# Stage boundaries without POOL's drain: blocks and barriers that meet by semaphores alone

## The chip, the core and the metric

The kernel runs on one core of a Trainium2 chip. The metric is the device time of one execution in microseconds (us), as the median of several runs. Five engines work side by side, each with a queue of its own: PE (matrix products), DVE (vector), ACT (scalar), POOL (GpSimd) and SP (here it only starts transfers). They meet only through semaphores. Transfers that SP or ACT start go through the hardware queue of the page; those that POOL starts go through the queue that the page calls software_dynamic, and are called software transfers below.

## What is computed

Two layers of a transformer over 512 latent tokens and 256 context tokens, width 1024, batch 1. Each layer is a mixer (layer 0: latent attention and windowed attention; layer 1: differential attention) and a mixture of experts. Cut to what matters here:

```python
for layer in range(2):
    a_lat = modulate(rmsnorm(h_lat, g_mix[layer]), sh_ml, sc_ml)
    y_lat, y_ctx = even_mixer(...) if layer % 2 == 0 else odd_mixer(...)
    h_lat = h_lat + gt_ml * y_lat
    f_lat = modulate(rmsnorm(h_lat, g_ffn[layer]), sh_fl, sc_fl)
    # top 8 of 64 experts a token, one shared expert
    y = moe_ffn(f, *moe_args)
    h_lat = h_lat + gt_fl * y
return rmsnorm(h_lat, g_final)
```

## The kernel before, in words

The program is written engine by engine, with all waits written out. It is a row of eight stages. Each stage is one `nc.Block()`, in which each engine gets its own list of work, and is followed by one call of `end_stage`. The stages, with the line of their `nc.Block()`, which is the line that the profile gives to a block's end: the front (L292: modulation and the projections of layer 0), the attention of layer 0 (L783), the output projection and routing of a layer (L1029, run twice), the mixture of experts of a layer (L1386, run twice), the mixer of layer 1 (L2074) and the last sum and norm (L1911). In order they end at L292, L783, L1029, L1386, L2074, L1029, L1386, L1911.

What stands between two stages is the same each time:

- The block's end. Each engine runs a DRAIN. PE, ACT, DVE and SP report to a semaphore with their DRAIN and wait for a release. POOL collects: behind its own DRAIN it waits until the four have reported, and releases them.
- `end_stage`, L173: POOL alone runs another DRAIN, which names the range of the stage's semaphores, and then an EVENT_SEMAPHORE_RANGE_CLEAR of that range.
- `end_stage`, L175: a second meeting of all engines, built as the first, with a DRAIN on each engine, POOL's too.

```python
            nc.clear_and_free_semaphores(held)
            held.clear()
            nc.all_engine_barrier()
```

POOL's work within the stages: in the front four memsets and the software transfers of L358 to L365 (eight of `B_gains`, one each of `B_gq` and `B_gkv`, four of `h`); in L783 a memset and two copies; in L1029 additions (L1210, L1212); in a mixture of experts, above all, the gather of the token rows of each group of 128 slots (`rows_in`, L1448) and the scatter of each group's result (`rows_out`, L1453), all as indirect software transfers; in L2074 six software transfers of `mod_d` (L2357, L2359) and, at the end, one multiplication (L2363); in L1911 nothing. At the end of its list in a mixture of experts POOL waits until its last scatters have landed:

```python
                        for j in range(2):
                            pool.wait_ge(s_sc[j], 16 * ((NGR - j + 1) // 2))
```

The next stage reads what was scattered (`y_d`), and SP starts those loads when the barrier is passed (L2093 in L2074's stage, L1916 in the last).

Of the kernel before, what the change touches and what calls it, by code (L numbers as in the profile page):

```python
# [156 lines left out]
def build(nc, a, out):  # L157
    with ExitStack() as whole:
# [12 lines left out]
        def end_stage():  # L171

            nc.clear_and_free_semaphores(held)  # L173
            held.clear()
            nc.all_engine_barrier()  # L175

        def dram(name, shape, dt=F32):
            return nc.dram_tensor(name, shape, dt, kind="Internal").ap()
# [44 lines left out]
        def stage_front(t_, wq0):  # L223
# [5 lines left out]
            with ExitStack() as ctx:  # L229
# [59 lines left out]
                use = {u: n for n, u in enumerate(uses)}  # L289
                call = {u: n for n, u in enumerate(calls)}  # L290

                with nc.Block() as block:  # L292
                    @block.sync
                    def _(sp):
                        def rows(t):
# [405 lines left out]
        def stage_attend0(t_, o, fT, ahead):  # L701
# [45 lines left out]
            with ExitStack() as ctx:  # L747
# [32 lines left out]
                    first = (n + 1) // 2  # L780
                    return (0, b) if b < first else (1, b - first)

                with nc.Block() as block:  # L783
                    @block.sync
                    def _(sp):
                        sp.dma_start(sink[:], a["wa_sink"][0:1, :].to_broadcast([P, 8])).then_inc(s_sink, 16)
# [189 lines left out]
        def stage_out(l, nt, o, fT, lg, sel, su, w_out_in, gain_in, ahead):  # L976
# [5 lines left out]
            with ExitStack() as ctx:  # L982
# [43 lines left out]
                        uses.append(("F", t - 1))  # L1026
                use = {u: n for n, u in enumerate(uses)}

                with nc.Block() as block:  # L1029
                    @block.sync  # L1030
                    def _(sp):

# [247 lines left out]
        def stage_moe(l, nt, fT, lg, sel, su, o, raw):  # L1280
# [11 lines left out]
            with ExitStack() as ctx:  # L1292
# [90 lines left out]

                    return eng.value_load(ctl_i[0:1, NCTL:NCTL + 1], min_val=1, max_val=plan.extras)

                with nc.Block() as block:  # L1386
                    @block.sync
                    def _(sp):
                        sp.dma_start(wd, kview(a["ws_down"][l])).then_inc(s_wd_, 16)
# [500 lines left out]
        def stage_last():  # L1890
# [4 lines left out]
            with ExitStack() as ctx:  # L1895
# [12 lines left out]
                s_v, s_pe, s_h, s_rt, s_out0, s_acc = S("v"), S("pe"), S("h"), S("rt"), S("o"), S("acc")  # L1908
                s_out, s_act, s_dve = [S("out0"), S("out1")], S("act"), S("dve")
                rows_of = y_d[1].rearrange("(t p k) d -> t p k d", p=P, k=TOPK)  # L1910
                with nc.Block() as block:  # L1911
                    @block.sync
                    def _(sp):
                        for t in range(NL):
# [63 lines left out]
        def stage_mix1(o, raw):  # L1978
# [3 lines left out]
            with ExitStack() as ctx:  # L1982
# [88 lines left out]

                steps = [(u, of_step(u)) for u in range(UNITS + 1)]

                with nc.Block() as block:  # L2074
                    @block.sync
                    def _(sp):
                        def weights(hd, pieces=range(WS)):
# [408 lines left out]
        with ExitStack() as right:  # L2486
            with ExitStack() as att:
                t_ = dict(qmT=sb(att, "qmT", [MQ, MH, NT * P]), kmT=sb(att, "kmT", [MQ, MH, NT * P]),
                          vM=sb(att, "vM", [P, NT, MH * MV]), qsT=sb(att, "qsT", [P, SH // 2, NT * P]),
                          ksT=sb(att, "ksT", [P, NT * P]), vS=sb(att, "vS", [P, NT, SKV * SD]))  # L2490
                stage_front(t_, wq0)
                end_stage()
                fT, lg, sel = routing(right, 0, NT, "right")
                o = sb(right, "o", [P, NT, D], side="right")
                ahead = [nc.alloc_semaphore(f"w_out{k}") for k in range(KD - 2)]
                stage_attend0(t_, o, fT, ahead)
                end_stage()
            su = sb(right, "su", [P, 2, SUS, FF], side="right")[:]
            stage_out(0, NT, o, fT, lg, sel, su, a["wa_out"][0], None, ahead)
            end_stage()  # L2500
            across = ExitStack()
            raw = sb(across, "raw", [P, 2 * KD * DC])
            stage_moe(0, NT, fT, lg, sel, su, o, raw)
            end_stage()
        with ExitStack() as right:
            o = sb(right, "o1", [P, NT, D], side="right")
            stage_mix1(o, raw)
            end_stage()
            across.close()
            with ExitStack() as left:  # L2510
                fT, lg, sel = routing(left, 1, NL, "left")
                su = h[:, NL:NT].rearrange("p t d -> p (t d)").rearrange("p (c u f) -> p c u f", c=2, u=NL)
                stage_out(1, NL, o, fT, lg, sel, su, a["wc_out"][0], a["gc_sub"][0], [])
                end_stage()
                stage_moe(1, NL, fT, lg, sel, su, o, None)
                end_stage()
        stage_last()
        end_stage()

# [22 lines left out]
```

## Time and profile before

| | us |
|---|---|
| median of 3 runs | 2668.22 (2666.01 to 2672.07) |
| the profiled execution's own time | 2665.35 |
| its span, first to last instruction | 2663.6 |

The mean granted TensorE clock over the span is 0.949 of full speed. The span is 1.75 us shorter than the execution's time; the rest lies before the first and behind the last instruction. In the profile an engine's name with a q (POOLq) is its sequencer: waits, branches, DRAINs and started transfers stand there and are not counted as busy time, so a DRAIN shows only in the views that list a line's instructions.

### The profile page before, as it was taken

To read this page: it belongs to the slowest core of one execution; us is meant where nothing else is said; L and a number is where in the kernel's file an instruction comes from. 1 tells how busy PE (TensorE), PEld (TensorE's weight loads), DVE (VectorE), ACT (ScalarE), POOL (GpSimd) and SP (SyncE) were. 2 spreads that over 40 slices of the span, in tenths; PEclk is the share of its full clock that TensorE was granted. 3 is DMA by queue.
4 is the path that set the end of the run, shared out by engine and by line. 5 is a ranking of instruction groups with operands and counts; after the bars stand their busy time and mean duration, and the time that the engine had idled before them with its cause. 6 is when DMAs were issued, how large, how long until landed. Compare 5 with 4: busy or idle time off the path is not lost. (4 is left out here: it accounts for less than half of the span.)

```text
span 2663.6 us, 34023 instructions
## 1 busy us (share of the span) xinstructions
PE 2346.1 (88%) x13438; PEld 1248.2 (47%) x13438; DVE 833.9 (31%) x1715; ACT 656.2 (25%) x1413; POOL 279.3 (10%) x260
## 2 busy tenths in 40 slices
PE   7999999898899999999992889997879988898864
PEld 3544555575544333333330868885744333333322
DVE  2332556526511010010104946555561000000005
ACT  1111444421011121211112444444301111111111
POOL 1000000031011111111110000000211111111100
PEclk9999999998999999999996989998979999999987
DMA  8565200212479999999984611100356999999967
GB/s 325 193 233 193 80 1 1 84 63 101 190 295 359 368 385 407 391 361 376 380 306 181 243 36 37 48 13 11 137 219 259 420 405 415 420 415 401 410 250 300
DMA packets 122205, 646.55 MB, mean 243 GB/s; under 512 B 18648, under 2 KB 29912, under 8 KB 60352
## 3 DMA queue, kind: packets, MB, share of 16 engines
q1 hardware_dynamic: 92512, 556.21, 53.7%
q0 software_dynamic: 29248, 87.12, 8.4%
q8 instruction: 108, 1.77, 0.3%
q10 hardware_dynamic: 288, 1.05, 0.1%
q14 instruction: 49, 0.40, 0.0%
HBM read 604.38 MB, written 57.75 MB: 249 GB/s over the span
## 5 line engine op out<-in xcount | busy, mean ns | idle before, releaser
L1578 PE MATMUL E_psG<-E_gu,E_xT 128*32 128x512 f32 (+2 forms) x2576 | 530.5, 614 | 45.8 <-DMA E_gu<-in_we_up_dram 27.3
L1872 DVE TENSOR_TENSOR E_hh<-E_sil,E_psG 128x256 f32<-128x256 f32 x96 | 40.5, 422 | 1094.0 <-ACT E_sil L1711 1094.0
L1578 PE MATMUL E_psG<-o,E_xT 128*32 128x512 f32 (+2 forms) x912 | 275.3, 613 | 20.3 <-DMA E_gu<-in_we_up_dram 20.3
L1578 PEld LDWEIGHTS E_psG<-E_gu,E_xT 128*32 128x32 f32 (+2 forms) x2576 | 158.6, 122 | 266.1 <-issue 259.9
L1592 PE MATMUL E_psY<-E_dn,E_hT 128*32 128x512 f32 (+1 forms) x1288 | 261.8, 596 | 1.5 <-ACT E_hT L1714 1.5
L1711 ACT ACTIVATE E_sil<-E_psG 128x256 f32<-128x256 f32 x96 | 37.0, 385 | 669.7 <-PE E_psG L1578 669.7
L1453 POOL DMA_INDIRECT y_d<-E_yb,E_sca x94 | 94.5, 1006 | 995.9 <-ACT E_yb L1717 980.1
L1717 ACT ACTIVATE E_yb<-E_psY,E_wgt 128x1024 f32<-128x1024 f32 x96 | 107.1, 1116 | 289.3 <-PE E_psY L1592 289.3
L1578 PE MATMUL E_psG<-raw,E_xT 128*32 128x512 f32 (+2 forms) x464 | 148.4, 594 | 1.2 <-DVE E_xT L1869 1.2
L1578 PE MATMUL E_psG<-fT,E_xT 128*32 128x512 f32 (+2 forms) x496 | 148.4, 594 | 0.5 <-ACT E_xT L1708 0.5
L1592 PE MATMUL E_psY<-o,E_hT 128*32 128x512 f32 (+2 forms) x456 | 134.4, 596 | 0.0
L1571 PEld LDWEIGHTS E_psX<-cst,E_tmp 128*128 128x128 f32 x768 | 94.2, 193 | 73.3 <-issue 73.3
L150 PE MATMUL I_psC<-I_w_hi,I_aT_hi 128*128 128x384 f32 (+1 forms) x336 | 111.2, 331 | 16.0 <-DVE I_aT_lo L2257 12.4
L654 PE MATMUL B_psC<-w_in,B_aT 128*128 128x288 f32 (+3 forms) x384 | 122.0, 472 | 2.0 <-ACT B_aT L398 2.0
L1578 PEld LDWEIGHTS E_psG<-o,E_xT 128*32 128x32 f32 (+2 forms) x912 | 75.1, 122 | 100.2 <-issue 98.8
L1592 PEld LDWEIGHTS E_psY<-E_dn,E_hT 128*32 128x32 f32 (+1 forms) x1288 | 71.3, 119 | 97.8 <-issue 90.8
L1571 PE MATMUL E_psX<-cst,E_tmp 128*128 128x128 f32 x768 | 109.2, 285 | 0.0
L152 PE MATMUL I_psC<-I_w_hi,I_aT_lo 128*128 128x384 f32 (+1 forms) x336 | 107.4, 320 | 0.0
L151 PE MATMUL I_psC<-I_w_lo,I_aT_hi 128*128 128x384 f32 (+1 forms) x336 | 107.3, 319 | 0.0
L1448 POOL DMA_INDIRECT E_tmp<-f_d,E_gat x94 | 95.3, 1014 | 37.3 <-issue 36.2
L942 ACT ACTIVATE C_prob<-C_psS,C_nmax 128x768 f32<-128x768 f32 (+3 forms) x96 | 67.8, 707 | 120.7 <-DVE C_nmax L880 62.9
L654 PEld LDWEIGHTS B_psC<-w_in,B_aT 128*128 128x128 f32 x384 | 72.1, 192 | 45.1 <-issue 23.1
(396 smaller groups left out, 3656.0 us busy)
## 6 DMA issues: line engine op xcount, KB each, us to landing
E_gu<-in_we_gate_dram SPq DMA_DIRECT2D x78, 1024.0 KB, 4.8
E_gu<-in_we_up_dram SPq DMA_DIRECT2D x78, 1024.0 KB, 6.8
E_dn<-in_we_down_dram SPq DMA_DIRECT2D x78, 1024.0 KB
h<-in_w_ada_dram SPq DMA_DIRECT2D x40, 1024.0 KB, 4.8
o<-in_we_gate_dram SPq DMA_DIRECT2D x26, 1024.0 KB
o<-in_we_up_dram SPq DMA_DIRECT2D x26, 1024.0 KB
o<-in_we_down_dram SPq DMA_DIRECT2D x26, 1024.0 KB
I_ring<-y_d SPq DMA_DIRECT2D x24, 1024.0 KB, 7.0
```

The lines of the kernel that those rows point to most:

```text
L150: nc.tensor.matmul(acc, xh, wh, start=(start and i == 0), stop=False)
L151: nc.tensor.matmul(acc, xh, wl, start=False, stop=False)
L152: ins = nc.tensor.matmul(acc, xl, wh, start=False, stop=(stop and i == n - 1))
L654: ins = nc.tensor.matmul(acc[:, 0:n], aT[:, k], w_in[:, k, c0:c0 + n], start=(k == 0), stop=(k == KD - 1))
L942: nc.scalar.activation(prob[:, i % 3, 0:len(ks) * P], psS[:, i % 2, c0:512 + CTX], ACT.Exp, bias=nmax[:, Q, u:u + 1], accum_out=ssum[:, Q, ...
L1448: pool.indirect_dma_start(xb[:, j], None, f_d[l][0:nt * P], bass.IndirectOffsetOnAxis(ap=index.bitcast(U32), axis=0), bounds_check=nt * P ...
L1453: pool.indirect_dma_start(y_d[l], bass.IndirectOffsetOnAxis(ap=index.bitcast(U32), axis=0), yb[:, j], None, bounds_check=nt * P * TOPK - 1 ...
L1571: ins = nc.tensor.transpose(psX[:, k // 4, k % 4], x[:, k], ident)
L1578: ins = nc.tensor.matmul(psG[c:c + n, 0].rearrange("p (v f) -> p v f", v=2), xT[:, k, c:c + n], slots[s][0][:, :, k], start=(k == 0), stop ...
L1592: ins = nc.tensor.matmul(psY[c:c + w, n], hT[:, j, k, c:c + w], slots[s][1][:, k, n * 512:(n + 1) * 512], start=(k == 0), stop=(k == KF - 1))
L1717: nc.scalar.activation(yb[:, j].rearrange("p (b n) -> p b n", b=2), psY[:], ACT.Copy, scale=wgt[:, i]).then_inc(done, 1)
L1872: V.tensor_tensor(hh[:], sil[:], psG[:, 0, FF:2 * FF], ALU.mult).then_inc(done, 1)
```

## The change

All six `nc.Block()` in the source (L292, L783, L1029, L1386, L1911, L2074) become `nc.Block(no_gpsimd_drain=True)`, and the barrier in `end_stage` becomes `nc.all_engine_barrier(sem_only=True)`.

```diff
             nc.clear_and_free_semaphores(held)
             held.clear()
-            nc.all_engine_barrier()
+            nc.all_engine_barrier(sem_only=True)
...
-                with nc.Block() as block:
+                with nc.Block(no_gpsimd_drain=True) as block:
```

In the built program each of the eight stage ends then reads so:

- POOL: two DRAINs are gone, that of the block's end and that of L175. POOL's DRAIN of L173, the one that names the range of semaphores, stays with its range clear; it stands between the two meetings, as before. In the built program it is the same kind of instruction as the other two, with that range added.
- PE, ACT, DVE and SP: the block's end still has its DRAIN, but the report to the semaphore is an instruction of its own behind it. The DRAIN of L175 is replaced by a plain semaphore instruction.

Before the change POOL has 25 DRAINs in the program, after it 9; the other engines 17 and 9. No computing instruction and no transfer is added, removed or moved on any engine.

## Rows read from the trace of the kernel before

**Rows 1.** The page: the span, and each engine's busy time, share and instructions.
```profile
span 2663.6 us, 34023 instructions
PE 2346.1 (88%) x13438; PEld 1248.2 (47%) x13438; DVE 833.9 (31%) x1715; ACT 656.2 (25%) x1413; POOL 279.3 (10%) x260
```

**Rows 2.** L1386 (layer 0): instruction, count, ns min/median/max, first and last start us.
```profile
L1386 ACTq DRAIN  x1: 1146/1146/1146, 1409.3 to 1409.3; - x1
L1386 POOLq COMPARE_BRANCH  x1: 33/33/33, 1414.5 to 1414.5; - x1
L1386 POOLq DRAIN  x1: 9397/9397/9397, 1414.9 to 1414.9; - x1
L1386 SPq EVENT_SEMAPHORE  x1: 17/17/17, 1424.5 to 1424.5; - x1
```

**Rows 3.** The same view of L1386's second run (layer 1).
```profile
L1386 ACTq DRAIN  x1: 1146/1146/1146, 2588.5 to 2588.5; - x1
...
L1386 POOLq DRAIN  x1: 6677/6677/6677, 2593.8 to 2593.8; - x1
```

**Rows 4.** Instructions in order of time, where the next stages start: start, us, what.
```profile
1425.45 1.29 SPq L2093 DMA_DIRECT2D I_ring<-y_d  x3
...
2601.62 1.85 SPq L1916 DMA_DIRECT2D H_rows<-y_d  x4
```

**Rows 5.** Stretches A:B: length, busy us (count) by engine, PEclk, DMA share, GB/s.
```profile
1414.50:1424.40 9.90, 0.00 (x0) 0.00 (x0) 0.00 (x0) 0.00 (x0) 0.00 (x0) 0.50 0.00 1
...
2593.70:2600.60 6.90, 0.00 (x0) 0.00 (x0) 0.00 (x0) 0.00 (x0) 0.00 (x0) 0.50 0.00 0
```

**Rows 6.** L1448 and L1453, by layer: register moves, one before each indirect transfer.
```profile
L1448 POOLq MOVE  x57: 29/29/43, 721.5 to 1358.9; - x57
...
L1453 POOLq MOVE  x56: 29/29/38, 750.1 to 1410.4; - x56
...
L1448 POOLq MOVE  x41: 29/29/38, 2003.4 to 2517.6; - x41
...
L1453 POOLq MOVE  x40: 29/29/29, 2032.1 to 2589.7; - x40
```

**Rows 7.** L292: the DRAINs of POOL and SP at the front's end.
```profile
L292 POOLq DRAIN  x1: 1201/1201/1201, 124.2 to 124.2; - x1
...
L292 SPq DRAIN  x1: 7/7/7, 267.2 to 267.2; - x1
```

**Rows 8.** POOL's groups by line: first and last of the front's six groups of transfers.
```profile
L358 POOL DMA_DIRECT2D B_gains<-in_g_mix_dram x4 | 2.3, 585 | 0.3 <-POOL B_gains L354 0.3
...
L365 POOL DMA_DIRECT2D h<-in_ctx_dram x2 | 1.1, 530 | 68.6 <-DVE B_an L446 68.6
```

**Rows 9.** L2074 and L1029: DRAINs.
```profile
L2074 POOLq DRAIN  x1: 3529/3529/3529, 1854.7 to 1854.7; - x1
L2074 DVEq DRAIN  x1: 5208/5208/5208, 1854.7 to 1854.7; - x1
...
L1029 POOLq DRAIN  x2: 2496/2502/2507, 598.0 to 1917.0; - x2
```

**Rows 10.** POOL in order of time: the last work before these DRAINs.
```profile
598.01 2.39 POOL L1212 TENSOR_TENSOR D_f<-D_f,D_fadd 128x1024 f32<-128x1024 f32 x1 [3.11 <-DVE D_f L1197]
...
1428.12 1.10 POOL L2359 DMA_DIRECT2D o<-mod_d  x2
1854.72 2.93 POOL L2363 TENSOR_TENSOR o<-o,I_ost 128x1024 f32<-128x1024 f32 x1 [425.51 <-DVE I_ost L2347]
```

**Rows 11.** L173 and L175 over all eight stage ends: POOL's sequencer.
```profile
L173 POOLq DRAIN  x8: 93/113/172, 267.4 to 2663.0; - x8
L173 POOLq EVENT_SEMAPHORE_RANGE_CLEAR  x8: 135/231/399, 267.6 to 2663.1; - x8
...
L175 POOLq DRAIN  x8: 34/34/46, 267.9 to 2663.3; - x8
```

More of the change, by code:

```diff
@@ L781, in place @@
                     return (0, b) if b < first else (1, b - first)
-                with nc.Block() as block:
+                with nc.Block(no_gpsimd_drain=True) as block:
                     @block.sync
@@ L1027, in stage_out @@
                 use = {u: n for n, u in enumerate(uses)}
-                with nc.Block() as block:
+                with nc.Block(no_gpsimd_drain=True) as block:
                     @block.sync
@@ L1384, in extras_of @@
                     return eng.value_load(ctl_i[0:1, NCTL:NCTL + 1], min_val=1, max_val=plan.extras)
-                with nc.Block() as block:
+                with nc.Block(no_gpsimd_drain=True) as block:
                     @block.sync
@@ L1910, in stage_last @@
                 rows_of = y_d[1].rearrange("(t p k) d -> t p k d", p=P, k=TOPK)
-                with nc.Block() as block:
+                with nc.Block(no_gpsimd_drain=True) as block:
                     @block.sync
@@ L2072, in stage_mix1 @@
                 steps = [(u, of_step(u)) for u in range(UNITS + 1)]
-                with nc.Block() as block:
+                with nc.Block(no_gpsimd_drain=True) as block:
                     @block.sync
```

## The prediction

> **What bounds the kernel now.** I read the page first: PE is busy for 88% of the span, POOL for 10% [rows 1]. So most of this kernel is PE's, and a change at eight stage ends can only move the few microseconds in which no engine works. For those I read the lines of the blocks' ends one by one, since DRAINs show nowhere else.
>
> In layer 0's mixture of experts ACT is the last of the other engines: its DRAIN ends at 1409.3 + 1.1 = 1410.4. POOL waits until 1414.5 for its last scatters to land, and then its DRAIN runs from 1414.9 for 9.397 us. SP passes the barrier at 1424.5 [rows 2]. Layer 1 is the same in small: ACT is done at 2589.7, POOL's DRAIN runs from 2593.8 for 6.677 us [rows 3]. The next stages start with loads of what was scattered, at 1425.45 and 2601.62 [rows 4], so all of this time is on the path. In these two stretches no engine works, and the DMA engines move 1 and 0 GB/s [rows 5]. The DRAIN therefore does not wait for data that is still on its way.
>
> What does it do? Its length follows the number of software transfers since POOL's DRAIN before. The register moves count them: 57 + 56 = 113 in layer 0, 41 + 40 = 81 in layer 1 [rows 6]. 9397 / 113 = 83.2 ns, 6677 / 81 = 82.4 ns. The front's DRAIN takes 1201 ns for 14 transfers (six groups of 4, 4, 1, 1, 2 and 2), 85.8 ns each [rows 7, 8]. In L2074 the DRAIN also covers POOL's last multiplication: that ends at 1854.72 + 2.93 = 1857.65, the DRAIN at 1854.7 + 3.53 = 1858.2, and the 0.5 to 0.6 us between them stand for six transfers, some 80 to 100 ns each [rows 9, 10]. In L1029 there are no software transfers, and there the DRAIN ends with the work: 598.0 + 2.496 = 600.5 against 598.01 + 2.39 = 600.4 [rows 9, 10]. So the price is about 84 ns a software transfer, whatever its size, beyond the end of POOL's work. Nothing of it is worked off in the background: the mixture of experts has 690 us between its first and last transfer [rows 6] and is charged for all 113 at the end.
>
> **The change part by part.**
>
> *The block's DRAIN on POOL.* Two of the eight stand on the path, with 9.4 + 6.7 = 16.1 us. The others are covered: the front's runs at 124.2, and SP comes last at 267.2 [rows 7]; L2074's ends at 1858.2, and DVE's runs to 1854.7 + 5.2 = 1859.9 [rows 9]. L1029's DRAINs start at 598.0 and 1917.0 and end with POOL's own work.
>
> The question is whether the 84 ns go with the DRAIN or stay behind. One POOL DRAIN stays at each end, that of L173, and it comes next after the removed one. Its rows, 93 to 172 ns [rows 11], do not decide this: in each of its eight executions a DRAIN had just done the work. The bounds are therefore nothing (it keeps its 0.1 to 0.2 us) and the full 84 ns a transfer. I take the full price. The nearest rows are the four DRAINs with transfers before them, which all pay it; the one that stays is the same kind of instruction; and the work is not done by waiting. Then:
>
> - Mixture of experts: the 9.4 and 6.7 us move from L1386 to L173. The other engines pass the first meeting early and wait in the second. Gain 0.
> - Front: 14 transfers are now paid at 267, where SP's arrival no longer covers them: 14 x 85.8 ns = +1.2 us.
> - L2074: 6 transfers, paid at 1860 behind DVE's DRAIN: +0.5 us.
> - L783, L1029 and L1911 have no software transfers: 0. POOL's computing there ended long before.
>
> The Trainium skill bears on this in "PSUM — Partial Sum Buffer", section "Engine vs sequencer instructions": a drain waits until its engine is entirely idle. By that rule the DRAIN that stays inherits what the removed one waited for, and the sum is the one above. The trace shows more than the rule says, namely a price a transfer while nothing runs.
>
> *POOL's DRAIN of L175.* All other engines wait for POOL here. The bar is 34 to 46 ns [rows 11]. It saves at least 0.03 us and, with as much again for fetching it, some 0.07 us, eight times: -0.6 us (-0.3 to -0.8).
>
> *The other engines.* The report now stands behind the DRAIN as an instruction of its own. It counts only where such an engine comes last, six ends of eight. Semaphore instructions show as bars of 17 ns [rows 2]; between nothing and 0.1 us I take 0.05, six times: +0.3 us. At L175 they wait for POOL anyway: 0.
>
> Sum: +1.2 + 0.5 - 0.6 + 0.3 = +1.4 us. The profiled execution took 2665.35 us, 2.87 under the median; its forecast is 2666.8, and that of the median 2668.2 + 1.4 = 2669.6 us. What a measurement of this kernel tells from no change is 0.2%, 5.3 us.
>
> **The rivals.**
>
> *The price goes with the DRAIN (27%).* The DRAIN of L173 names a range, and its bar goes from 93 to 172 ns [rows 11]; it may be handled another way than a plain one and charge nothing for transfers. Then -9.4 - 6.7 - 0.6 + 0.3 = -16.4 us: 2651.8 us. All of it would arrive, since the loads behind it wait for the barrier alone [rows 4]. Against it stands that no DRAIN with transfers before it is cheap in this trace. The Trainium skill has a rule that leads here: "VectorE: DVE Perf Modes", section "The DRAIN you can't avoid", tells of DRAINs on all engines that take a constant 12 ns or so. The trace does not bear it out for POOL, whose DRAINs run from 34 to 9397 ns; it adds nothing to the chance.
>
> *The price is put off to the end (5%).* L173 charges nothing, but POOL's queue must be settled before the execution ends: 113 + 81 + 14 + 6 = 214 transfers at 83 ns, 17.8 us behind the span. -16.4 + 17.8 = +1.4 us: 2669.6 us in all, with a span that is 16 us shorter. The 1.75 us that now lie around the span leave no room for a hint either way.
>
> *Slower: the DRAIN that stays pays more (6%).* It does something for each semaphore of its range, so its price a transfer may be higher than the plain one's. With nothing to settle the plain DRAIN takes 34 ns and this one at least 93 [rows 11]. At that ratio a transfer would cost 84 x 93 / 34 = 230 ns, 214 of them 49.2 us in place of the 16.1 on the path: 2668.2 + 49.2 - 16.1 - 0.3 = 2701 us. It decides from (16.1 + 0.3 + 5.3) / 214 = 101 ns a transfer; the four rows lie at 82 to 100, and the more exact ones below 86.
>
> **How the numbers follow.** The forecast has 62%. The likeliest time is 2669.6 us; by its bounds and the spread of the three runs (2666 to 2672) its own range is 2665 to 2674. The rival that gains holds 27% around 2651.8. To leave out no more than 2 in 10 the range must take it in: 2649 to 2674. Faster is the first rival, 0.27. Same is the forecast and the price put off, 0.67. Slower is 0.06.
>
> **What the changed profile would show.** If I am right, the bars of L173's DRAIN become about 1.3, 9.5, 0.6 and 6.8 us at the front, L1386, L2074 and L1386 again, while the other four stay near 0.1; ACT, PE and DVE pass the first meeting at about 1415.0 and 2594.0 and the second at about the old times. If the first rival is right, those bars stay under 0.2 us, and the loads of `y_d` start some 9 us earlier, then some 16. If the price is put off, the span falls and the execution's time does not. A bar of L173 over 11.5 us behind 113 transfers would speak for the slower case. What would make me wrong most simply is that the DRAIN with a range is another instruction in what it does, not only in what it names.

## The result and the profile after

| | before | after |
|---|---|---|
| median of 7 runs, us | 2666.01 (2656.14 to 2672.07) | 2645.84 (2638.95 to 2650.56) |
| the profiled execution's own time, us | 2665.35 | 2645.84 |
| its span, us | 2663.6 | 2644.0 |

The ratio is 0.9936 with a 95% interval of 0.9919 to 0.9954: 17.1 us less (12.3 to 21.6) on the median of before. The forecast was no change, 2669.6 us; the measured time lies below the range as well. What came is the first rival, that the price goes with the DRAIN, which had stated -16.4 us.

The lines of L1386's first end in the trace after (instruction, count, ns min/median/max, first and last start us):

```profile
L1386 ACTq DRAIN  x1: 1144/1144/1144, 1404.1 to 1404.1; - x1
L1386 POOLq COMPARE_BRANCH  x1: 33/33/33, 1409.3 to 1409.3; - x1
L1386 SPq EVENT_SEMAPHORE  x1: 17/17/17, 1409.6 to 1409.6; - x1
```

They answer to [rows 2]. POOL's wait for the last scatters ends at 1409.3 and SP passes the first meeting at 1409.6, where it took from 1414.5 to 1424.5 before. The line of POOL's DRAIN is gone. The question was whether it comes back one step later, at L173, whose lines over all eight ends are these:

```profile
L173 POOLq DRAIN  x8: 88/102/158, 268.5 to 2643.5; - x8
L173 POOLq EVENT_SEMAPHORE_RANGE_CLEAR  x8: 134/232/398, 268.7 to 2643.6; - x8
```

It does not: the longest is 158 ns, where I had 9.5 us, and none differs by more than some 20 ns from [rows 11]. The next stages' loads start accordingly (in order of time: start us, us, what):

```profile
1410.44 1.84 SPq L2093 DMA_DIRECT2D I_ring<-y_d  x3
...
2582.10 1.28 SPq L1916 DMA_DIRECT2D H_rows<-y_d  x3
```

POOL's wait ends at its branch; the line for both layers, first and last start, is this before, and below it after:

```profile
L1386 POOLq COMPARE_BRANCH  x2: 33/33/33, 1414.5 to 2593.7; - x2
```
```profile
L1386 POOLq COMPARE_BRANCH  x2: 33/36/38, 1409.3 to 2580.9; - x2
```

From the end of that wait to the loads it was 1425.45 - 1414.5 = 10.95 us and 2601.62 - 2593.7 = 7.9 us [rows 4]. After, it is 1410.44 - 1409.3 = 1.1 us and 2582.10 - 2580.9 = 1.2 us. That is 9.8 + 6.7 = 16.5 us less. The spans of the two profiles differ by 19.6 us. The other 3 us lie within stages, where the two profiles differ both ways. The largest piece is layer 0's L1029 stage: from L783's end to its own it takes 117.8 us in the profile of before and 114.2 in that of after, and 114 to 120 in those of the experiments, whether or not they have POOL's DRAINs. L2074's stage goes the other way, from 435.3 to 437.6 us.

### The profile page after: what moved, and what is told of

Its sections match the earlier page's. It is cut to its first block and busy times, and to the rows that moved or that the text cites. A ratio compares the mean times of both kernels' runs of the same rounds, so it can differ in the third digit from the quotient of the medians.

```text
span 2644.0 us, 34039 instructions
## 1 busy us (share of the span) xinstructions
PE 2346.1 (89%) x13438; PEld 1246.3 (47%) x13438; DVE 833.1 (32%) x1715; ACT 655.5 (25%) x1413; POOL 278.8 (11%) x260
## 5 line engine op out<-in xcount | busy, mean ns | idle before, releaser
L1453 POOL DMA_INDIRECT y_d<-E_yb,E_sca x94 | 94.3, 1004 | 996.1 <-ACT E_yb L1717 986.0
L1448 POOL DMA_INDIRECT E_tmp<-f_d,E_gat x94 | 95.0, 1011 | 37.5 <-issue 36.7
```

Of the source, the lines that this page charges most:

```text
L1448: pool.indirect_dma_start(xb[:, j], None, f_d[l][0:nt * P], bass.IndirectOffsetOnAxis(ap=index.bitcast(U32), axis=0), bounds_check=nt * P ...
L1453: pool.indirect_dma_start(y_d[l], bass.IndirectOffsetOnAxis(ap=index.bitcast(U32), axis=0), yb[:, j], None, bounds_check=nt * P * TOPK - 1 ...
```

## The experiments

A DRAIN without a range of semaphores is called plain. The price of a plain DRAIN is called 84 ns a software transfer below, as in the prediction. Two theories stood after the result. *Discarded*: the DRAIN with the range of semaphores drops what is due for the software transfers, and a plain DRAIN behind it finds nothing. *Left lying*: it does not touch it, and the next plain POOL DRAIN pays.

**1. The blocks alone.** The barrier of L175 keeps its DRAINs, so that a plain POOL DRAIN stands right behind that of L173.

```diff
-            nc.all_engine_barrier(sem_only=True)
+            nc.all_engine_barrier()
```

(against the changed kernel)

> Only the blocks lose POOL's DRAIN; the barrier of L175 keeps its DRAINs, so a plain POOL DRAIN comes right behind the one of L173. Theory 'discarded' (the DRAIN with the range drops what is due for the stage's software transfers): L175's DRAIN stays at 34 to 46 ns, time about 0.6 us over the changed kernel, some 2649 us where before is 2666. Rival 'left lying' (the DRAIN with the range does not touch it, the next plain one pays): L175's DRAIN takes about 1.2, 9.4, 0.5 and 6.7 us behind the front, L1386, L2074 and L1386, and the time is that of before plus about 1.5 us.

Ratio to before 0.9919 (0.9899 to 0.9938): the whole gain. L173 and L175 in its trace:

```profile
L175 POOLq DRAIN  x8: 40/42/51, 269.2 to 2648.5; - x8
```
```profile
L173 POOLq DRAIN  x8: 88/104/158, 268.7 to 2648.1; - x8
```

No plain DRAIN of L175 takes over 51 ns, though up to 113 transfers went before it with only L173's DRAIN between. "Left lying" is out, and with it the rival of the price put off: there is nothing left to pay.

**2. The barrier alone.** The blocks of the kernel before, with the new barrier.

```diff
-            nc.all_engine_barrier()
+            nc.all_engine_barrier(sem_only=True)
```

> Only the barrier of L175 loses its DRAINs; the blocks keep POOL's. Both theories: POOL's DRAIN of L1386 stays at 9.4 and 6.7 us, L173 at about 0.1 us, the time within 1 us of before (-0.6 us). If instead a third of the gain or more comes with it (-6 us), the barrier's own DRAINs are worth more than their bars.

Ratio 0.9999 (0.9984 to 1.0013). L1386:

```profile
L1386 POOLq DRAIN  x2: 6672/7982/9292, 1416.6 to 2599.4; - x2
```

This half of the change is worth nothing that can be measured; the prediction's -0.6 us for L175's DRAIN is too small for it. Its +0.3 us for the other engines' reports is not in this kernel: here SP, for one, has one semaphore instruction at each of L1386's ends, as before, and in experiment 1's trace it has two.

**3. What a plain DRAIN charges for.** The changed kernel with work for POOL in the last stage. The stage is longer by it; only the bars are read.

```diff
+                    @block.gpsimd
+                    def _(pool):
+                        pool.drain()
+                        for i in range(16):
+                            pool.dma_start(scr[0:1, 16 * i:16 * i + 1], a["x"][0, 0:1, 0:1]).then_inc(s_try[0], 16)
+                        pool.wait_ge(s_try[0], 256)
+                        pool.drain()
+                        for i in range(16):
+                            pool.dma_start(scr[:, 1024 + 64 * i:1088 + 64 * i], a["x"][0, 0:P, 0:64]).then_inc(s_try[1], 16)
+                        pool.wait_ge(s_try[1], 256)
+                        pool.drain()
...
+                        pool.drain()
+                        pool.drain()
```

> The changed kernel, with work for POOL in the last stage, where it had none: a plain DRAIN; 16 software transfers of one element, landed, a plain DRAIN; 16 of 128 x 256 bytes, landed, a plain DRAIN; 48 of one element, landed, a plain DRAIN, and another. For the bars alone: the stage is longer by this work. 'Discarded': the first DRAIN takes under 0.1 us. 'Left lying': it pays for all 214 transfers of the stages before, about 18 us. Both: the second and third take about 1.3 us each if the price goes by the number of transfers and not by their size (the third is several times the second if it goes by descriptors), the fourth about 4 us, the last 34 ns.

The five DRAINs in their order in the program:

```profile
L1916 POOLq DRAIN  x1: 57/57/57, 2578.5 to 2578.5; - x1
...
L1920 POOLq DRAIN  x1: 1366/1366/1366, 2594.9 to 2594.9; - x1
...
L1924 POOLq DRAIN  x1: 1349/1349/1349, 2611.8 to 2611.8; - x1
...
L1928 POOLq DRAIN  x1: 3957/3957/3957, 2640.9 to 2640.9; - x1
...
L1929 POOLq DRAIN  x1: 46/46/46, 2644.8 to 2644.8; - x1
```

The first finds nothing of the 214 transfers before. Sixteen transfers of one element cost 1366 ns, sixteen of 128 x 256 bytes 1349 ns, 48 of one element 3957 ns: 82 to 85 ns each, with no part for the size. (3957 - 1349) / 32 = 81.5 ns for one more.

**4. A plain DRAIN before each scatter.** The kernel before; in each mixture of experts POOL waits for ACT there anyway.

```diff
                                 pool.wait_ge(s_y, g - 1)
+                                G.drain()
                                 rows_out(g % 2, sca[:, g - 2:g - 1], s_sc[g % 2])
```

> The kernel before, with one more plain POOL DRAIN before each scatter of a mixture of experts, where POOL waits for ACT anyway. If a plain DRAIN pays some 84 ns for each software transfer since the last plain DRAIN, each new one takes about 0.2 us, L1386's at the end about 0.1 us in place of 9.4 and 6.7, and the time comes to within 2 us of the changed kernel: some 2650 where before is 2666. If the price hangs on the stage's end and not on the count, L1386's stays at 9.4 and 6.7 us and the time is that of before or higher.

Half right: L1386's DRAIN fell as stated, but the time did not, 0.9992 (0.9978 to 1.0005). L1386, and the new DRAINs of layer 0 (its line is L1499):

```profile
L1386 POOLq DRAIN  x2: 113/113/113, 1422.8 to 2592.1; - x2
```
```profile
L1499 POOLq DRAIN  x55: 113/8863/14394, 765.7 to 1418.5; - x55
```

The new DRAINs of layer 0 take not 0.2 but 8.9 us in the median (1.6 us in layer 1): a plain DRAIN also waits for software transfers that are still on their way. Here is one of them, and then the gather that stands ahead of it in POOL's list, with the time from issue to landing (the gather's bar starts later than the DRAIN's, since POOL was still at the scatter before it):

```profile
L1499 POOLq DRAIN  x1: 13207/13207/13207, 949.7 to 949.7; - x1
```
```profile
L1448 POOL DMA_INDIRECT E_tmp<-f_d,E_gat x1: 1017/1017/1017, 950.7 to 950.7; - x1
...
DMA to landing us min/median/max: 12.1/12.1/12.1
```

The gather lands at 950.7 + 12.1 = 962.8 and the DRAIN ends at 949.7 + 13.2 = 962.9. Where nothing was on its way a new DRAIN takes the expected 0.2 us (201 ns at 2218.1). POOL's next scatter and gather start only behind the DRAIN, and the view of L1448 in layer 0 lists who waited for gathers (us, times):

```profile
  PE E_psX L1572: 10.3, 7
```

In the kernel before nobody waits for a gather of that stage. The stretch of the stage in which PE has no gap there, and the same stretch here (length, busy us by engine):

```profile
866.00:1395.00 529.00, 529.00 (x3616) 199.57 (x3612) 49.00 (x88) 105.04 (x178) 86.94 (x86) 1.00 0.97 373
```
```profile
860.00:1390.00 530.00, 519.65 (x3526) 195.77 (x3520) 47.79 (x86) 101.91 (x173) 85.97 (x85) 0.99 0.95 365
```

The first is before, the second the experiment. PE, the bound of this stage, is idle for 10.4 us that it was not: in layer 0 the middle took more than the end gave. The next stages' loads start here:

```profile
1424.05 1.29 SPq L2094 DMA_DIRECT2D I_ring<-y_d  x3
...
2593.32 0.81 SPq L1917 DMA_DIRECT2D H_rows<-y_d  x2
```

From the barrier ahead of it to those loads, layer 0's stage takes 1424.05 - 622.2 = 801.9 us, where it took 1425.45 - 628.6 = 796.9 before. In layer 1, where PE waits for no gather, most of the gain stayed: 2593.32 - 1947.5 = 645.8 us against 2601.62 - 1947.6 = 654.0. The two nearly cancel, in line with the ratio.

**5. One plain DRAIN under cover.** Again the kernel before; a single DRAIN, where all earlier transfers have landed.

```diff
                                 pool.wait_ge(s_y, g - 1)
+                                if g == NGR - 1:
+                                    G.drain()
                                 rows_out(g % 2, sca[:, g - 2:g - 1], s_sc[g % 2])
```

> The kernel before, with one more plain POOL DRAIN in each mixture of experts, ahead of the scatter of the third group from the end, where all transfers before have landed and POOL waits some 11 us for the next result. It should take about 107 x 84 ns = 9.0 us in layer 0 and 75 x 84 ns = 6.3 us in layer 1, under PE's work; the DRAIN of L1386 is left with 6 transfers or fewer, about 0.3 to 0.5 us. If the price is only a matter of where it is paid, the time falls by about 9.0 + 6.3 = 15 us, a ratio of 0.994. If the late scatter holds ACT or PE up, up to 9 us of that are lost.

Ratio 0.9949 (0.9933 to 0.9965). The new DRAIN (its line is L1500) and L1386's:

```profile
L1500 POOLq DRAIN  x2: 6433/7740/9047, 1389.3 to 2555.9; - x2
```
```profile
L1386 POOLq DRAIN  x2: 292/292/293, 1409.6 to 2581.6; - x2
```

The price is paid in full, for 110 and 78 transfers (all but those of the last three scatters; 82 ns each), and the ratio shows no cost of it where PE covers it. So the 16.1 us were lost by their place, as the prediction had it.

**6. The DRAIN with a range first.** The kernel before, with a DRAIN that names the two semaphores of the scatters, ahead of the block's plain one. In the built program `pool.dma_reset(range)` is a POOL DRAIN of the sort that stands at L173: it carries a range and the mark `is_reset_sema`.

```diff
                         for j in range(2):
                             pool.wait_ge(s_sc[j], 16 * ((NGR - j + 1) // 2))
+                        pool.dma_reset(range(s_sc[0].num, s_sc[1].num + 1))
```

> The kernel before, with one POOL DRAIN that names a range of semaphores at the end of POOL's list in a mixture of experts, ahead of the block's plain DRAIN. The range holds the two semaphores of the scatters only, not those of the gathers. Theory 'all discarded': the plain DRAIN of L1386 behind it takes under 0.1 us in place of 9.4 and 6.7, and the time is that of the changed kernel within 2 us, a ratio of 0.992 to 0.995. Rival 'discarded by its range': the plain DRAIN still pays for the gathers, 57 x 84 ns = 4.8 and 41 x 84 ns = 3.4 us, and half of the gain comes. Rival 'the order or the meeting between them matters': the plain DRAIN stays at 9.4 and 6.7 us and the time at that of before.

Ratio 0.9938 (0.9924 to 0.9951). The new DRAIN (L1502), and the plain one that comes next:

```profile
L1502 POOLq DRAIN  x2: 61/64/68, 1409.4 to 2582.1; - x2
```
```profile
L1386 POOLq DRAIN  x2: 43/118/192, 1409.8 to 2582.2; - x2
```

This settles it within the kernel before: one DRAIN with a range, of 61 and 68 ns, takes away what 9.4 and 6.7 us were paid for, that of the gathers too, whose semaphores are not in its range. The plain DRAIN that follows takes 192 ns in layer 0, over the 0.1 us that was stated, and 43 ns in layer 1; what the 192 ns are spent on no row shows. All transfers had landed before it, by the kernel's own waits.

**7. Which ends.** The kernel before with `no_gpsimd_drain=True` at L1386 alone, and the changed kernel with POOL's DRAIN put back at L1386 alone.

```diff
-                with nc.Block() as block:
+                with nc.Block(no_gpsimd_drain=True) as block:
```

(at L1386; the other kernel has the reverse edit there)

> The kernel before, with the one block of the mixture of experts (L1386, run twice) without POOL's DRAIN; the other blocks and the barrier as before. If only the two DRAINs on the path count, this alone gives the gain of the whole change: a ratio of 0.992 to 0.995, L175's DRAIN under 0.1 us. If the six other ends and the barrier's DRAINs carry part of it, less than that.

> The changed kernel, with POOL's DRAIN put back in the block of the mixture of experts alone. Same theory: L1386's DRAIN takes 9.4 and 6.7 us again and the time is that of before within 1.5 us, a ratio of 0.999 to 1.000. If the other ends carry part of the gain, a ratio below 0.998.

Ratios 0.9947 (0.9929 to 0.9966) and 1.0006 (0.9993 to 1.0019). In the first POOL has no DRAIN left at L1386, and its DRAINs of L175 take 34 to 48 ns. The second one's L1386:

```profile
L1386 POOLq DRAIN  x2: 6677/7984/9292, 1409.8 to 2588.9; - x2
```

The two ends of the mixture of experts are the whole gain; the other six, the barriers and the reports of the other engines are worth nothing that a measurement shows.

## Why the prediction was wrong, point by point

- *What bounds the stage ends.* Right. POOL's DRAIN at L1386 stood alone on the path, with 9.4 and 6.7 us; experiments 5 and 7 show it from both sides, and 16.5 us went from just there.
- *84 ns a software transfer since the last DRAIN, whatever its size, not worked off by waiting.* Right, for a plain DRAIN: experiment 3 gives 82 to 85 ns. One thing was missing. I had read that the DRAIN does not wait for data on its way, from stretches in which nothing was on its way [rows 5]; experiment 4 shows that it does wait if something is.
- *The step that failed: "I take the full price"* for the DRAIN of L173, which "comes next after the removed one". It pays nothing for transfers: 158 and 151 ns behind 113 and 81 of them, where 9.4 and 6.7 us were forecast. I had three grounds. The four DRAINs with transfers before them were all of the plain kind, so they bore on another instruction. "The same kind of instruction" was a judgement from its name, and it left something out: in the built program, before the change too, the DRAIN of L173 carries not only a range but also the mark `is_reset_sema`, which no plain one has. Experiment 6 shows that a DRAIN with both does something else, which the prediction gave as the simplest way to be wrong; which of the two makes the difference no run separates. That the work is not done by waiting was true, and beside the point: whatever the work is, no later DRAIN was charged for it (experiments 1 and 3). With that step the other two terms fall: +1.2 us in the front and +0.5 us in L2074 never came, since L173's bars there are 127 and 100 ns after.
- *What rows 11 held.* The bar of L173 goes roughly with the semaphores that it names: in the built program the ranges hold 19 to 68, with 94 ns for 19 and 172 and 164 ns for 68, and experiment 6 adds 61 and 68 ns for two. That was a sign that this DRAIN works through semaphores and not through transfers, and I listed it under the rival, at 27%.
- *The rule of the Trainium skill in "PSUM — Partial Sum Buffer", "Engine vs sequencer instructions"*, that a drain waits for an idle engine: the plain DRAINs agree with it and do more. That the DRAIN of L173 would therefore pay what the removed one had paid was my step, and the runs refute it. What the one with a range waits for no run here shows, since POOL had always been idle before it (for at least 2.4 us ahead of every L173, before and after).
- *The passage of the Trainium skill in "VectorE: DVE Perf Modes", "The DRAIN you can't avoid"*, a constant of about 12 ns: it speaks of the DRAINs of the runtime's preamble and postamble. Those of the stage ends are the program's own, so it was no rule that led to the case that came; after the change L173's take 88 to 158 ns.
- *L175 and the other engines' reports, -0.6 and +0.3 us.* Experiment 2 holds the first alone, 0.9999 (0.9984 to 1.0013). The second kernel of experiment 7 holds both, the reports at six of the eight ends: 1.0006 (0.9993 to 1.0019). So their sum is within 0.2% of nothing, and neither size is measured.
- *The other rivals.* The price put off to the end is refuted by experiments 1 and 3, and the time around the span stayed at 1.8 us. The slower case needed a dearer DRAIN at L173 and got a cheaper one.

What stays open: what the 84 ns are spent on, which no row shows; what a DRAIN with a range does in place of that work; and what it does when transfers are still under way, which was not tried.

## What to carry to other kernels

Look for the DRAIN of POOL at the end of any stage with many software transfers: here it charges 82 to 86 ns for each since the last one, in a place that the busy rows do not show, and it matters only where POOL comes last. Here it could be left out: the program's own semaphores tell of every transfer's landing, and in each kernel without it a DRAIN with a range followed. Where only another plain one follows, that one should pay instead, since a plain one is charged for all transfers since the last DRAIN; no run here tried this at a stage's end. Or it can be paid earlier under another engine's work, but then only where nothing is on its way, since it waits for that too. When the price of a removed instruction seems to pass to the next one of its name, compare what both name and what their length follows before taking one for the other.

## What was unexpected of the hardware

Two DRAINs of one name on the same engine differ by a factor of more than 50 behind the same 113 transfers: 9397 ns for the plain one before the change, 158 ns for the one with a range of semaphores after it, and 61 to 68 ns with a range of two. The one with a range also clears what a plain one would charge for transfers whose semaphores it does not name. And one element or 32 KB a transfer made no difference to a plain DRAIN: 85.4 and 84.3 ns each.
